# Constants of a decoder step: first weight chunk in two contiguous halves, constants packed in rows, identity and layer norm rows built on GpSimd

## The edit

The first chunk is stored in HBM as two contiguous blocks of 512 KB, one per half (`w_first`), and the others follow in `w_all`. Mask, sinks and both caches are one array of 529 floats a partition (`att_rows`, 2116 bytes), ws and bs one of 1548 (`gm_rows`), the convolution's constants one of 288 (`conv_rows`); the tiles of before are views of them. The identity is no longer loaded: GpSimd fills it with ones and keeps the diagonal. The layer norm's rows are loaded as one row of 1024 floats in one partition, and GpSimd broadcasts it to 128. GpSimd's queue has these ahead of the select of ws. The core of the diff:

```diff
-            sp.dma_start(W[:, c % NW, :], w_all[c]).then_inc(w_in[c % NW], 16)
+            sp.dma_start(W[:, c % NW, :], w_all[c - 1]).then_inc(w_in[c % NW], 16)
...
         load_x(0)
-        sp.dma_start(W[:, 0, 0:CH // 2], w_all[0, :, 0:CH // 2]).then_inc(w0_in, 16)
+        sp.dma_start(W[:, 0, 0:CH // 2], w_first[0]).then_inc(w0_in, 16)
         load_x(1)
-        sp.dma_start(W[:, 0, CH // 2:CH], w_all[0, :, CH // 2:CH]).then_inc(w_in[0], 16)
+        sp.dma_start(W[:, 0, CH // 2:CH], w_first[1]).then_inc(w_in[0], 16)
         load_w(1)
         load_w(2)
         sp.dma_start(Xp[:, :, :], x_prev).then_inc(x_in[2], 16)
         sp.dma_start(ropesb[:, :, :], rope).then_inc(rope_in, 16)
-        sp.dma_start(ident[:, :], eye).then_inc(eye_in, 16)
         load_w(3)
-        for dst, src in ((band, mask), (bandE, mask_ex)):
-            sp.dma_start(dst[:, :], src).then_inc(band_in, 16)
-        sp.dma_start(snk[:, :, :], sink_rows).then_inc(sink_in, 16)
-        sp.dma_start(snE[:, :], sink_ex).then_inc(sink_in, 16)
-        sp.dma_start(Kc[:, 0:P], k_cache).then_inc(cache_in, 16)
-        sp.dma_start(Vc[:, :], v_cache).then_inc(cache_in, 16)
+        sp.dma_start(attsb[:, :], att_rows).then_inc(att_in, 16)
+        sp.dma_start(attE[:, :], att_ex).then_inc(attE_in, 16)
         load_w(4)
-        sp.dma_start(lnvb[:, :, :], lnv).then_inc(lnv_in, 16)
+        sp.dma_start(lnrow[:, :], lnv).then_inc(lnv_in, 16)
         load_w(5)
-        sp.dma_start(ws[:, :, :], ws_t).then_inc(ws_in, 16)
-        sp.dma_start(wsE[:, :, :], ws_ex).then_inc(ws_in, 16)
-        sp.dma_start(bs[:, :, :], bs_t).then_inc(bs_in, 16)
+        sp.dma_start(gmsb[:, :], gm_rows).then_inc(gm_in, 16)
+        sp.dma_start(wsE[:, :, :], ws_ex).then_inc(wsE_in, 16)
         load_w(6)
-        sp.dma_start(cpar[:, :, :, :], conv_par).then_inc(conv_in, 16)
-        sp.dma_start(cst[:, :, :, :], conv_state).then_inc(conv_in, 16)
+        sp.dma_start(convsb[:, :], conv_rows).then_inc(conv_in, 16)
...
-        pool.wait_ge(ws_in, 32)
+        nc.gpsimd.memset(ident[:, :], 1.0).then_inc(eye_one, 1)
+        pool.wait_ge(eye_one, 1)
+        nc.gpsimd.affine_select(out=ident[:, :], in_=ident[:, :], compare_op=ALU.is_equal, fill=0.0, base=0,
+                                pattern=[[-1, P]], channel_multiplier=1).then_inc(eye_set, 1)
+        pool.wait_ge(lnv_in, 16)
+        nc.gpsimd.partition_broadcast(lnvb[:, :, :].rearrange("p a c -> p (a c)"), lnrow[:, :]).then_inc(lnv_rdy, 1)
+        pool.wait_ge(gm_in, 16)
         nc.gpsimd.affine_select(out=ws[:, :, :], in_=ws[:, :, :], compare_op=ALU.is_ge, fill=0.0, base=0,
                                 pattern=[[0, HEADS], [1, P]], channel_multiplier=-1).then_inc(tri_done, 1)
...
-        dve.wait_ge(lnv_in, 16)
+        dve.wait_ge(lnv_rdy, 1)
...
-        pe.wait_ge(eye_in, 16)
+        pe.wait_ge(eye_set, 1)
...
         pe.wait_ge(tri_done, 1)
+        pe.wait_ge(wsE_in, 16)
...
-        "w_all": w_all, "cols": cols, "eye": np.eye(P, dtype=f),
-        "lnv": np.broadcast_to(np.stack([a["ln_v_g"][0], a["ln_v_b"][0]])[None], (P, 2, GMW)),
+        "w_first": w_all[0].reshape(P, 2, CH // 2).transpose(1, 0, 2), "w_all": w_all[1:], "cols": cols,
+        "lnv": np.concatenate([a["ln_v_g"][0], a["ln_v_b"][0]])[None],
...
+            "att_rows": np.concatenate([
+                mask, sink_rows, a["cache_swa_v"][0, c].reshape(P, P),
+                a["cache_swa_k"][0, c].transpose(1, 2, 0).reshape(P, P), np.zeros((P, 1), f)], axis=1),
```

More of the change, by code:

```diff
@@ L68, with build @@
 LATE = 22
-def build(nc, x_own, x_prev, w_all, cols, rope, eye, lnv, ws_t, ws_ex, bs_t, mask, mask_ex, sink_rows, sink_ex,
-          k_cache, v_cache, conv_par, conv_state,
+N_ATT = 2 * P + 2 * HEADS + P + P + 1
+N_GM = HEADS * P + 4 * T
+N_CONV = NPAIR * 2 * 4 + NPAIR * 2 * 2
+def build(nc, x_own, x_prev, w_first, w_all, cols, rope, lnv, att_rows, gm_rows, att_ex, ws_ex, conv_rows,
           y, k_prompt, v_prompt, gm_prompt, gm_sample, k_sample, v_sample, v_new, conv_new):
@@ L89, in build @@
     ident, ones, warm = sb("ident", [P, P]), sb("ones", [P, P]), sb("warm", [P, 1])
+    lnrow = sb("lnrow", [1, 2 * GMW])
     ropesb = sb("ropesb", [P, 2, TK])
@@ L93, in build @@
     V2, VE = sb("V2", [P, 2, P]), sb("VE", [EX, P])
-    band, bandE = sb("band", [P, 2 * P]), sb("bandE", [ER, T + P])
+    attsb, attE = sb("attsb", [P, N_ATT]), sb("attE", [ER, T + P + 2])
+    band = attsb[:, 0:2 * P]
+    snk = attsb[:, 2 * P:2 * P + 2 * HEADS].rearrange("p (a h) -> p a h", a=2)
+    Vc = attsb[:, 2 * P + 2 * HEADS:3 * P + 2 * HEADS]
+    Kc = attsb[:, 3 * P + 2 * HEADS:N_ATT]
+    bandE, snE = attE[:, 0:T + P], attE[:, T + P:T + P + 2]
     Qz, Pe = sb("Qz", [P, EX, HEADS]), sb("Pe", [ER, T + P])
     PTe, PTx = sb("PTe", [P, 2, ER]), sb("PTx", [EX, ER])
-    Kc, Vc = sb("Kc", [P, P + 1]), sb("Vc", [P, P])
-    snk, snE = sb("snk", [P, 2, HEADS]), sb("snE", [ER, 2])
     mx, nm, sm, es, ri = (sb(n, [P, KVH, GRP]) for n in ("mx", "nm", "sm", "es", "ri"))
@@ L105, in build @@
     z, cc = sb("z", [P, NCC, 2, T]), sb("cc", [P, NCC, 2, T])
-    cpar, cst = sb("cpar", [P, NPAIR, 2, 4]), sb("cst", [P, NPAIR, 2, 2])
+    convsb = sb("convsb", [P, N_CONV])
+    cpar = convsb[:, 0:NPAIR * 8].rearrange("p (j s n) -> p j s n", j=NPAIR, s=2)
+    cst = convsb[:, NPAIR * 8:N_CONV].rearrange("p (j s n) -> p j s n", j=NPAIR, s=2)
     cq = sb("cq", [P, NPAIR, 2])
@@ L135, in build @@
     lnvb = at("lnvb", [P, 2, GMW], R_B)
-    ws = at("ws", [P, HEADS, P], R_B + size(2, GMW))
+    gmsb = at("gmsb", [P, N_GM], R_B + size(2, GMW))
+    ws = gmsb[:, 0:HEADS * P].rearrange("p (h t) -> p h t", h=HEADS)
+    bs = gmsb[:, HEADS * P:N_GM].rearrange("p (a t) -> p a t", a=4)
     R_C = R_B + size(2, GMW) + size(HEADS, P)
-    gvT, bs, U, YA = (at(n, [P, 4, T], R_C + i * size(4, T)) for i, n in enumerate(("gvT", "bs", "U", "YA")))
+    gvT, U, YA = (at(n, [P, 4, T], R_C + i * size(4, T)) for i, n in ((1, "gvT"), (2, "U"), (3, "YA")))
     MGh, MGl = (at(n, [P, KT, T], R_A + i * size(KT, T), F16) for i, n in enumerate(("MGh", "MGl")))
@@ L279, in _ @@
         sp.dma_start(k_sample, Kc[:, 1:P + 1]).then_inc(stored, 16)
-        sp.wait_ge(cache_in, 32)
+        sp.wait_ge(att_in, 16)
         sp.dma_start(v_sample, Vc[:, :]).then_inc(stored, 16)
@@ L574, in _ @@
         dve.wait_ge(k_rdy, 1)
-        dve.wait_ge(cache_in, 32)
+        dve.wait_ge(att_in, 16)
         V.tensor_copy(Kc[:, P:P + 1], K[:, S:T]).then_inc(kc_rdy, 1)
@@ L647, in _ @@
         split_lo(GATE_LO_SPLITS[4])
-        dve.wait_ge(bs_in, 16)
+        dve.wait_ge(gm_in, 16)
         dve.wait_ge(mix_done, 1)
@@ L661, in _ @@
         TT(YA[:, :, :], YA[:, :, :], U[:, :, :], ALU.mult).then_inc(ya_rdy, 1)
-        dve.wait_ge(conv_in, 32)
+        dve.wait_ge(conv_in, 16)
         link(TT(cq[:, :, :], cpar[:, :, :, 0], cst[:, :, :, 0], ALU.mult))
@@ L1063 @@
     shared = {
-        "w_all": w_all, "cols": cols, "eye": np.eye(P, dtype=f),
-        "lnv": np.broadcast_to(np.stack([a["ln_v_g"][0], a["ln_v_b"][0]])[None], (P, 2, GMW)),
-        "ws_t": w_s.transpose(2, 0, 1), "ws_ex": ws_ex,
-        "bs_t": np.repeat(bs, GMW // HEADS, axis=0).reshape(4, P, T).transpose(1, 0, 2),
-        "mask_ex": mask_ex.reshape(ER, T + P),
-        "sink_rows": np.broadcast_to(np.stack([sinks, sinks])[None], (P, 2, HEADS)),
-        "sink_ex": np.tile(np.stack([sinks, sinks], axis=1), (EX, 1)),
-        "conv_par": par,
+        "w_first": w_all[0].reshape(P, 2, CH // 2).transpose(1, 0, 2), "w_all": w_all[1:], "cols": cols,
+        "lnv": np.concatenate([a["ln_v_g"][0], a["ln_v_b"][0]])[None],
+        "gm_rows": np.concatenate([
+            w_s.transpose(2, 0, 1).reshape(P, HEADS * P),
+            np.repeat(bs, GMW // HEADS, axis=0).reshape(4, P, T).transpose(1, 0, 2).reshape(P, 4 * T)], axis=1),
+        "ws_ex": ws_ex,
+        "att_ex": np.concatenate([mask_ex.reshape(ER, T + P), np.tile(np.stack([sinks, sinks], axis=1), (EX, 1))],
+                                 axis=1),
     }
+    sink_rows = np.broadcast_to(np.concatenate([sinks, sinks])[None], (P, 2 * HEADS))
     shared = {k: np.ascontiguousarray(v) for k, v in shared.items()}
```

17 lines of the change are left out of this document (8 added, 9 removed).

## What the kernel has to compute

```python
h = rms_norm(x, g_mix)
z = h @ w_in          # u 512 | v 512 | q 512 | k 128 | v 128 | gate_a 1024 | gate_b 1024
u, vg = gelu(z_u), layer_norm(gelu(z_v), ln_v_g, ln_v_b)
y_a = u * (tril(w_s) @ vg + b_s)              # in chunks of 128 positions, 8 groups
y_b = sink_softmax(q @ k.T * 64**-0.5, band mask, sinks) @ v    # window 128, 8 heads, 2 kv heads, rotary
x = x + (sigmoid(gate_a) * (y_a @ w_pa) + sigmoid(gate_b) * (y_b @ w_pb)) @ w_o
z = rms_norm(x, g_ffn) @ w_up                 # 1024 -> 6144
c = conv_b + sum(conv_w[t] * z[t - 2 : ...])  # causal, width 3
x = x + (gelu(c[:3072]) * c[3072:]) @ w_down
y = rms_norm(x, g_final)
```

## Where the time went without the edit

| | us |
|---|---|
| three timed runs, median | 230.15 |
| lowest and highest | 229.02, 230.85 |
| span of the profiled execution, slowest core (2) | 228.5 |
| spans of the eight cores | 225.5 to 228.5 |
| TensorE busy in the span, core 2 | 212.5 |
| VectorE, ScalarE, GpSimd busy | 188.3, 155.7, 26.6 |
| read from HBM in the span | 65.03 MB |

### One profiled run, no edit

One profiled execution on the slowest core, in us unless ns is written; L12 is line 12 of the kernel. 1 busy time (PEld: TensorE's weight loads), 2 busy tenths in 40 slices (PEclk: granted clock), 3 DMA queues, 4 the chain that ended last, 5 costly groups with the idle time before them and its releaser, 6 DMA issues.

```text
span 228.5 us, 6275 instructions; the slowest of 8 cores (225.5 to 228.5 us)
## 1 busy us (share of the span) xinstructions
PE 212.5 (93%) x2670; PEld 203.9 (89%) x2670; DVE 188.3 (82%) x359; ACT 155.7 (68%) x249; POOL 26.6 (12%) x53
## 2 busy tenths in 40 slices
PE   8579996999999999999999999999999999999950
PEld 7479994799878999999999999999999998999950
DVE  2437868949979899795989999999988899899573
ACT  3301737899679649505459899899987995888430
POOL 0000001000000000000001250615544121000000
PEclk9999997699999999999999999999999999999996
DMA  5999999999999999959999999999999999993002
GB/s 162 219 345 309 337 329 307 353 328 347 336 340 316 349 278 323 326 194 301 316 333 344 318 317 334 327 321 351 326 344 336 336 338 338 323 340 132 3 0 94
DMA packets 12350, 66.65 MB, mean 292 GB/s; under 512 B 1800, under 2 KB 3617, under 8 KB 4898
## 3 DMA queue, kind: packets, MB, share of 16 engines
q1 hardware_dynamic: 12178, 66.23, 88.1%
q10 hardware_dynamic: 144, 0.01, 0.1%
HBM read 65.03 MB, written 1.21 MB: 290 GB/s over the span
## 4 chain that ended last, share of the span: by engine, by line
PE 67%; DMA 12%; DVE 9%; SPq 6%; ACT 3%; issue 2%; DVEq 0%; ACTq 0%
PE PS L787 17%; PE PS L792 15%; PE PS L794 14%; PE PS L793 14%; DMA W<-in_w_all 12%; DVE Wl L494 4%; DVE cc L731 2%; PE PS L856 2%; PE PS L899 2%; SPq L241 1%; SPq L261 1%; PE PS L915 1%; ACT Wh L310 1%; PE PS L885 1%; SPq L253 1%
## 5 line engine op out<-in xcount | busy, mean ns | idle before, releaser
L494 DVE SCALAR_TENSOR_TENSOR Wl<-W,Wh 128x2048 f16<-128x2048 f32 x40 | 91.6, 2299 | 6.5 <-ACT Wh L310 6.4
L310 ACT ACTIVATE Wh<-W 128x2048 f16<-128x2048 f32 x40 | 75.2, 1900 | 7.4 <-DMA W<-in_w_all 7.3
L787 PE MATMUL PS<-H,W 128*128 128x131 f32 (+1 forms) x608 | 72.1, 276 | 3.6 <-DMA W<-in_w_all 3.6
L787 PEld LDWEIGHTS PS<-H,W 128*128 128x128 f32 x608 | 69.8, 189 | 4.5 <-DMA W<-in_w_all 4.3
L792 PE MATMUL PS<-Hh,Wh 128*128 128x131 f16 x336 | 60.6, 224 | 0.1
L793 PE MATMUL PS<-Hl,Wh 128*128 128x131 f16 x336 | 60.6, 222 | 0.0
L794 PE MATMUL PS<-Hh,Wl 128*128 128x131 f16 x336 | 60.6, 223 | 0.0
L792 PE MATMUL PS<-Gh,Wh 128*128 128x131 f16 x192 | 33.9, 223 | 0.5 <-DVE Gl L742 0.5
L476 POOL TENSOR_TENSOR cc<-cc,cq 128x2 f32<-128x2 f32 x24 | 19.4, 809 | 127.9 <-ACT cc L433 127.9
L792 PEld LDWEIGHTS PS<-Hh,Wh 128*128 128x128 f16 x336 | 32.9, 98 | 1.1 <-issue 0.9
L794 PE MATMUL PS<-Gh,Wl 128*128 128x131 f16 x192 | 33.9, 221 | 0.0
(11 more groups left out here) (192 smaller groups left out, 283.3 us busy)
## 6 DMA issues: line engine op xcount, KB each, us to landing
W<-in_w_all SPq DMA_DIRECT2D x58, 1024.0 KB, 11.8
W<-in_w_all SPq DMA_DIRECT2D x2, 512.0 KB, 6.9
X<-in_x_own SPq DMA_DIRECT2D x2, 262.0 KB, 4.5
out_y<-X SPq DMA_DIRECT2D x4, 131.0 KB
Xp<-in_x_prev SPq DMA_DIRECT2D x1, 512.0 KB, 14.8
lnvb<-in_lnv SPq DMA_DIRECT2D x1, 512.0 KB, 14.9
ws<-in_ws_t SPq DMA_DIRECT2D x1, 512.0 KB
bs<-in_bs_t SPq DMA_DIRECT2D x1, 262.0 KB, 16.7
```

The costliest lines, as they stand in the source:

```text
L310: A(Wh[:, s % NH, :], W[:, c % NW, :], ACT.Copy, scale=W_UP).then_inc(hi_done, 1)
L494: STT(Wl[:, s % NH, :], W[:, SPLIT[s] % NW, :], W_UP, Wh[:, s % NH, :], ALU.mult, ALU.subtract)\
L787: return MM(out, W[:, c % NW, blk(i)], x, start=first, stop=last)
```

## On the chip

Faster: a run takes 1.6% less time than it did.

| | before | after |
|---|---|---|
| timed runs, median | 230.44 | 226.29 |
| span of the profiled execution, slowest core | 228.5 (core 2) | 224.2 (core 6) |
| its time outside the span | 1.65 | 1.7 |
| spans of the eight cores | 225.5 to 228.5 | 220.3 to 224.2 |

The ratio is 0.9844, with a 95% interval of 0.9804 to 0.9885. The forecast was 224.3, so 2.0 us more than forecast are left. One of the four timed executions after took 248.17 us, with cores 2 and 3 at a granted clock of 0.87 and 0.86 (the median of the other three is 226.08), the ratios leave out executions like it where a kernel has others, and on the chip of the last four experiments every core was at 0.81 to 0.92 over its span, for the kernel before as well, so that those times are compared among themselves only.

The account below looks back on a forecast made before the run. TensorE and the DMA engines were both taken as almost full. Pause 2.1, clock 3.0 and head 1.3 us, with core 2 held to 5.9 by supply, gave a slowest span of 222.7, plus 1.65: 224.3 us; 8 in 10 for 221.0 to 228.0.

Parts of the forecast that it names:

- rival 1: Head: the slow first DMA stretch is start-up, so contiguous halves gain nothing; time 225.7 us, chance 0.22.
- Bytes ahead of chunk 5: Loads ahead of chunk 5: 0.58 MB less (1.7 us) and packing (0.5) land chunk 5 2.2 us earlier.
- The 0.5 for the packed transfer: Mask, sinks and caches as one transfer ahead of chunk 5: 0.5 us taken, between nothing and 0.8.
- The pause: Before the second half of the scores: TensorE's wait of 2.16 us for gvT goes, worth 2.1 us.
- The clock: TensorE from the scores to about 44 us: without the pause the clock stays up, worth 3.0 us.
- The head: Chunk 0's load, 4 to 10 us: contiguous halves gain 1.3 us, passed through by TensorE; bounds nothing to 2.5.
- whether the supply follows: Weight stream to the end: weights come 5.9 us earlier, holding core 2 to 5.9 of 6.4; other cores go free.
- Rival 2: Up projection: the wait moves to ScalarE's splits and supply takes the gain back; 226.7 to 228.0 us, chance 0.15.
- Which core is slowest: Spans after the change: core 2 222.6, core 7 222.7, core 0 222.1 us; slowest 222.7.
- Chunk 47 less than 4 us earlier: Late weight stream: if chunk 47 comes less than 4 us earlier, the prediction counts itself wrong.
- GpSimd at nothing: GpSimd's identity, broadcast (1.1 us taken, at most 20) and code switches: all covered, price nothing.
- The signs: Profile after: first split of chunk 5 at 29 to 31.5 us, clock 1.0, above 250 GB/s early, ScalarE waiting longer.

Follow-up runs that it names:

- the last four experiments: The change with 0.66 MB more behind chunk 8 or chunk 25, the change again, the kernel before with gvT's gelu ahead of chunk 5's split; 248.78, 249.52, 249.22, 251.72 us.
- e1: The change with chunk 0's halves strided again; 226.44 us, ratio 0.9870 to the kernel before.
- e3: The kernel before with identity and layer norm rows built on GpSimd, nothing packed, halves strided; 226.33 us, ratio 0.9867.
- e6: The kernel before with eight idle matmuls of ones in front of TensorE's wait for gvT; 231.40 us, ratio 0.9950.
- e2: The kernel before with chunk 0 as two contiguous halves alone; 229.56 us, ratio 1.0012.
- e4: The change with the layer norm rows loaded whole (512 KB) behind chunk 5, no broadcast; 226.54 us, ratio 0.9870.
- e8: The change with GpSimd's select of ws held back until the softmax's maxima are done; ratio 0.9847 to the kernel before.
- e9: The change with two extra loads (0.66 MB) behind chunk 8; 248.78 us, kernel before 250.22 on that chip at a lowered clock.
- e11: The change as it is, run again on another chip at a lowered clock; 249.22 us, kernel before 250.22 there.

## Looking back

### Why the prediction was right or wrong

The time, 226.29, lies within the 221.0 to 228.0 given for 8 in 10, but above the forecast's own 222 to 225.5. By its number rival 1 (225.7) is nearest.

**Bytes ahead of chunk 5: the mechanism right, the 2.2 us too small.** Chunk 5 lands 2.9 us earlier on core 2 and 3.1 on average. With the loads strided (e1, e3), so without the head's share, it is 2.7 to 2.9. The 0.5 for the packed transfer isn't needed: e3 has no packing and still 2.7, so it is the 0.58 MB that cost more than 1.7.

**The pause: right.** No wait for gvT on any core (2.2 us before on core 2).

**The clock: right in kind, a little too small.** 1.00 from 36 to 44 on every core. The scores of core 2 begin at 32.97 us (33.05 before), and chunk 6, behind the whole slow stretch, begins 6.0 us earlier, where 2.1 + 3.0 = 5.1 was said. Of the 0.9 over it 0.6 is that the sixteen matmuls now take 3.36 us on end and not twice 1.99. e6 and e2 show the cause: clock up without the pause and no byte less, clock down (0.57 on core 2 at 36 to 44) with contiguous halves and the pause.

**The head: sized about right, "so it passes through" wrong.** The 1.3 us were 1.0 at TensorE's chunk 1 (e2 and e4 against e1 and e3). At chunk 5 the shift with contiguous halves is 0.8 us larger on average (the change against e1), at chunk 26 0.1, and e2 leaves at most 0.3 us of the time. Rival 1 had this effect, but for a reason that is not the one: it took the slow stretch for start-up, and the rates follow the layout. The prediction took it for the layout because both cores are slow while chunk 0 is read, and that was right: in the earlier trace rows core 2 (194 GB/s) is the slow one of its pair, core 3 the other. The Trainium skill, DMA: Bandwidth & Descriptors, section Latency and other measured facts, has a contiguous layout as one cure for a slow row pitch, at pitches of 512 KiB and more where this one is 8 KB. The trace agrees in direction (188 to 256 GB/s on core 0 from e1 to e2), though the 2.5 us that the prediction made of the rule are more than the 1.0 seen.

**Supply: the step "whether the supply follows" failed.** It made one sum at the hole, 2.2 + 1.3 + 2.4 = 5.9 us, took it for what weights allow from there to the end, and let core 2 keep 5.9 and the others everything. Core 2 kept 4.8, of which 1.0 comes behind chunk 50, in a stretch whose length differs by up to 2.2 us between the 76 records. TensorE asks for weights at certain landings, and at each the shift of that one landing counts. Core 2 is 6.0 us ahead at chunk 6. It loses 1.4 ahead of chunk 8 in its wait for U, which stands behind the split of chunk 9, 0.8 ahead of chunk 10, of which 0.5 is a wait for PT, and 0.8 at chunk 26, in the middle of what the hole gives back. The row for chunk 47 was there and was named: ScalarE waited for it at 174.56 before, and the prediction called it "no store of slack". It did not make a bound of it. Rival 2 did. Its mechanism, a wait at ScalarE's splits in the up projection, holds after the change on cores 1, 4 and 6, and it held before on four. Its price, 226.7 to 228.0, was too high, since the bytes alone brought nearly 3 us and something of slice 17 did come back.

**Which core is slowest: not followed.** For the cores that it added up the sum is good: 222.1 for core 0 (measured 222.1), 222.7 for core 7 (222.9), 222.6 for core 2 (223.7). Part of that is luck, as core 0 was 6.0 us ahead at chunk 6 and 4.5 at chunk 26. The slowest span missed by 1.5 us (224.2 against 222.7) through core 6, which the sum never looked at. It had only half the clock loss (0.79 from 36 to 44 where core 2 had 0.57), so it had less to get back. It was 3.7 us ahead at chunk 5 and 4.1 at 17, and lost 1.4 at chunk 26, as shown above. It lost another 1.1 at chunk 47, which lands only 1.6 us earlier than before, and its chunk 50 begins 1.6 us earlier. ScalarE at that landing, and TensorE's waits from 170 to 200 us, of which core 6 had none before:

```profile
170.76 1.91 ACT L317 ACTIVATE Wh<-W 128x2048 f16<-128x2048 f32 x1 [0.92 <-DMA W<-in_w_all]
...
PE PS L804 <- DVE Gl L754: 0.7, 2, 0.5
```

"Chunk 47 less than 4 us earlier", which the prediction named as a sign against it, so came true on the core that sets the time (1.6 us), and not on core 2 (4.4 us, 174.54 to 170.12).

**GpSimd at nothing: right.** The broadcast takes 1.30 us, near the 1.1 taken and far from the upper 20. It is over at 28 us on core 2, and VectorE reads lnvb at 53.71 (L645). The code switches show nothing. By the Trainium skill, GPSIMD Engine Reference, section Instruction dispatch, a first call of freshly loaded code pays about 6 us more; here the select of the identity began 0.29 us behind the memset, at 1.29, so the measurement decides against that figure for this place. What is seen is a contest of GpSimd's select with VectorE's split: 1.14 and 3.19 us on core 6, 2.59 and 2.29 on core 2. It was there before as well (1.09 and 2.89 on core 2). e8 took it away and gained nothing.

**The signs.** First L317 at 29.1 to 30.7, broadcast before 40, clock 1.00, ScalarE waiting longer: as said. TensorE's waits for the first chunks are 3.0 us on core 2 (3.6). "More than 250 GB/s from 4 to 10 us" missed on five of eight cores: 245 on core 2, 215 to 271 on all.

### What to carry over

When a gain is early in a program that streams weights, look for every later place where an engine's queue has work on a chunk that has only just landed ahead of something TensorE waits for. At each such place TensorE keeps no more than the shift of that one landing and the slack that was there. To find them, take the interval from a landing to TensorE's next step over many cores: where it is the same to a few hundredths of a microsecond, TensorE follows that landing. Follow all cores, not only those that are slowest now: the ones with least to recover set the new time.

### What was not expected

- Reading half of each 8 KB row slows one core of a neighbouring pair and hardly the other: 188 and 247 GB/s, 269 and 190, 192 and 279, 258 and 210 in e1; contiguous 256 and 261, 254 and 265, 269 and 292, 247 and 228 in e2.
- e9's two transfers, 3144 and 2048 bytes out of each 8 KB row, held up chunk 9 by 3.0 us over e11, where 0.66 MB at 335 GB/s are 2.0. Whether the partial rows are the reason is not shown.
- At a clock of 0.85 to 0.90 the same change is worth 0.4% where it was 1.6% at the full clock on another chip. No run shows why.
